# One layer of a hybrid attention encoder on eight cores: forget rows and bias loads issued by ScalarE, gates one tick up, norm work moved in the schedule

**Profile.** The page is one execution under the profiler, slowest core; times in us unless marked ns, Lnnn a source line. Parts: engine busy times, 40 slices in busy tenths (PEclk is TensorE's granted clock), DMA queues, the critical chain, the costliest instruction groups (busy, mean ns, idle before and its releaser), DMA issues. The chain is left out here.

```text
span 652.9 us, 10138 instructions; the slowest of 8 cores (640.4 to 652.9 us)
## 1 busy us (share of the span) xinstructions
PE 588.8 (90%) x3717; PEld 531.8 (81%) x3717; DVE 408.5 (63%) x841; ACT 326.0 (50%) x610; POOL 242.9 (37%) x173
## 2 busy tenths in 40 slices
PE   3398978987999999999979999598999999999995
PEld 2398877877898889988878898487899999987884
DVE  1796597753589499576856346755646666554435
ACT  3135667776675566456444334546544443354301
POOL 1264440474797757857274445208000000000000
PEclk9685898998899999899998999899999999999998
DMA  7999648466777777715352352097745766568101
GB/s 223 337 316 321 186 162 260 146 168 222 242 207 258 232 274 211 226 66 180 98 194 97 103 198 106 0 292 226 256 158 179 244 226 193 164 231 338 41 2 64
DMA packets 46695, 124.79 MB, mean 191 GB/s; under 512 B 3710, under 2 KB 23606, under 8 KB 45494
## 3 DMA queue, kind: packets, MB, share of 16 engines
q1 hardware_dynamic: 46646, 124.15, 58.1%
HBM read 123.02 MB, written 1.11 MB: 190 GB/s over the span
## 5 line engine op out<-in xcount | busy, mean ns | idle before, releaser
L732 POOL TENSOR_TENSOR w_lo<-w_raw,w_hi 128x512 fp32r<-128x512 f32 (+1 forms) x64 | 87.8, 1399 | 117.5 <-ACT w_hi L1056 117.5
L1959 DVE TENSOR_TENSOR o_lo<-o_raw,o_hi 128x3072 fp32r<-128x3072 f32 (+2 forms) x22 | 67.4, 3064 | 34.1 <-ACT o_hi L1861 34.1
L85 PE MATMUL o_bank<-o_hi,in_t_hi 128*128 128x384 f32 (+1 forms) x256 | 84.5, 330 | 3.7 <-DVE in_t_lo L2004 3.0
L87 PE MATMUL o_bank<-o_hi,in_t_lo 128*128 128x384 f32 (+1 forms) x256 | 82.4, 322 | 0.0
L86 PE MATMUL o_bank<-o_lo,in_t_hi 128*128 128x384 f32 (+1 forms) x256 | 82.3, 322 | 0.0
L85 PE MATMUL p_acc<-w_hi,h_halves 128*128 128x264 f32 (+1 forms) x256 | 77.7, 304 | 2.7 <-DVE v_b L1538 2.7
L1861 ACT ACTIVATE o_hi<-o_raw 128x3072 fp32r<-128x3072 f32 (+2 forms) x24 | 61.3, 2557 | 29.2 <-PE o_bank L87 24.7
L87 PE MATMUL p_acc<-w_hi,h_halves 128*128 128x264 f32 (+1 forms) x256 | 74.7, 292 | 0.0
L86 PE MATMUL p_acc<-w_lo,h_halves 128*128 128x264 f32 (+1 forms) x256 | 74.5, 291 | 0.0
L85 PE MATMUL p_acc<-h_halves,w_hi 128*128 128x512 f32 (+1 forms) x184 | 66.2, 360 | 0.3 <-DVE y L1427 0.3
L86 PE MATMUL p_acc<-h_halves,w_hi 128*128 128x512 f32 (+1 forms) x184 | 62.9, 342 | 0.0
(11 more groups left out here) (240 smaller groups left out, 1428.1 us busy)
## 6 DMA issues: line engine op xcount, KB each, us to landing
o_raw<-in_w_gate_up SPq DMA_DIRECT2D x12, 1536.0 KB, 9.0
w_raw<-in_w_pan SPq DMA_DIRECT2D x24, 512.0 KB, 4.5
bias<-nf_rows SPq DMA_DIRECT2D x24, 512.0 KB, 7.1
tokens<-in_w_ada SPq DMA_DIRECT2D x24, 512.0 KB, 6.4
o_raw<-in_w_down SPq DMA_DIRECT2D x7, 1536.0 KB, 7.9
ada<-in_w_ada_mix SPq DMA_DIRECT2D x16, 512.0 KB, 14.4
tokens<-in_x_tok SPq DMA_DIRECT2D x15, 512.0 KB, 8.8
x_half<-in_x_half SPq DMA_DIRECT2D x7, 1024.0 KB, 8.5
```

The costliest lines, as they stand in the source:

```text
L85: nc.tensor.matmul(out, a_hi, b_hi, start=first, stop=False)
L87: return nc.tensor.matmul(out, a_lo, b_hi, start=False, stop=last)
L732: last = nc.gpsimd.tensor_tensor(w_lo[:, slot, rows, 0:w], raw_part(n)[:, rows, :], f32(w_hi[:, slot, rows, 0:w]), ALU.subtract)
L1959: nc.vector.tensor_sub(lo, whole, f32(hi)).then_inc(w_lo, 1)
```

**Old kernel.**

| what | value |
| --- | --- |
| time before, median of 3 runs | 653.5 us (652.2 to 666.0) |
| the profiled execution's own time | 654.6 us |
| its span on the slowest core | 652.9 us |
| spans of the 8 cores | 640.4 to 652.9 us |
| granted TensorE clock, mean of each core | 0.941 to 0.958 |
| TensorE matmul busy | 588.8 us (90%) |
| VectorE busy | 408.5 us (63%) |
| ScalarE busy | 326.0 us (50%) |
| GpSimd busy | 242.9 us (37%) |
| VectorE logits waiting for GpSimd's mask addition | 28.6 us in 9 waits |
| bias read back from memory, issue to landing | 7.1 us (median of 24) |

**Reference program.**

```python
h = rms_norm(x, g_norm_mix[l]) * (1.0 + scale_a) + shift_a
proj = h @ w_in[l]                       # 1024 -> qa, ka, va, qb, kb, vb, f_logit
log_f = jax.nn.log_sigmoid(f_logit + b_forget[l])
ya = swa_sink_attention(qa, ka, va, sinks[l], slopes)
yb = forgetting_attention(qb, kb, vb, log_f)
y = jnp.concatenate([rms_norm(ya, g_grp_a[l]), rms_norm(yb, g_grp_b[l])], axis=-1)
x = x + gate_a * (y @ w_out[l])
h = rms_norm(x, g_norm_ffn[l]) * (1.0 + scale_f) + shift_f
g, u = jnp.split(h @ w_gate_up[l], 2, axis=-1)
x = x + gate_f * ((jax.nn.silu(g) * u) @ w_down[l])
return rms_norm(x, g_final)

# forgetting attention, F = cumsum(log_f):
s = jnp.einsum('bqhd,bshd->bhqs', qb, k) * ATTN_SCALE
s = s + (transpose(Fq)[..., None] - Fk[:, :, None, :])
s = jnp.where(key_pos[None, :] <= q_pos[:, None], s, NEG_INF)
p = softmax(s, axis=-1)
```

**Modification.** The gates of each group of tokens come at tick 5 of the group instead of 6, and with them the store of the forget rows. That store, and the loads of the bias rows that read it back, are issued by ScalarE's queue; SyncE still issues the band loads. The mask has memory of its own instead of a part of a region used before by keys and values of group A, so its first load is at tick 2 without a wait. GpSimd's mask additions stand first in their tick, and a tick earlier for all pairs of heads but the first. The squares of the last four token tiles come two ticks later, the transposes of the last two norms two and four ticks later, the first late loads one tick later. VectorE takes the low half of the last part of the last 256 tokens from GpSimd. Some small statistics tiles now share memory.

```diff
--- before.py
+++ after.py
@@ -224,7 +224,7 @@
             self.slot_free[n] = tick["k", (hs - 3) // 2, 3, (hs - 3) % 2]
 
         self.stats = [None] + [(4 * g, 4) for g in range(NG)]
-        for g, first in {2: base[0] - 1, 3: base[0] + 3, 4: base[0] + 7}.items():
+        for g, first in {2: base[0] - 1, 3: base[0] + 3, 4: base[0] + 9}.items():
             for i in range(4):
                 b = self.stats[g][0] + i
                 extra[first + i].append(("sq", b))
@@ -234,21 +234,21 @@
             extra[first + 4].append(("nw", g))
         for b in range(4, 7):
             loads[b - 2].append(("st", b))
-        self.rt_at = {1: 1, base[0] + 4: 2, base[0] + 9: 3, base[0] + 12: 4}
-
-        self.gates_at = {base[g] + 6: g for g in range(NG)}
+        self.rt_at = {1: 1, base[0] + 4: 2, base[0] + 11: 3, base[0] + 16: 4}
+
+        self.gates_at = {base[g] + 5: g for g in range(NG)}
         for g in range(NG):
             extra[base[g] + 4].append(("fd", g))
-            loads[base[g] + 6].append(("nf", g))
-            loads[base[g] + 6 + 2 * (g == 0)].append(("mask", g))
+            loads[base[g] + 5].append(("nf", g))
+            loads[base[g] + 5 if g else 2].append(("mask", g))
         for u, (kind, g, p, s) in enumerate(self.units):
             if kind == "b" and s == (1 if g < NG // 2 else 0):
-                extra[at[u] - 1].append(("mk", u))
+                extra[at[u] - (2 if p else 1)].insert(0, ("mk", u))
 
         self.LATE = [3, 4, 2]
         NLATE = DT * len(self.LATE)
         self.late_sum_at = {}
-        loads[base[0] + 12].append(("late0", 0))
+        loads[base[0] + 13].append(("late0", 0))
         loads[base[3]].append(("gate_bias", 0))
         for v, first in enumerate((base[0] + 14, base[1] + 7, base[2] + 10)):
             for i in range(DT):
@@ -387,7 +387,7 @@
     k_a = at("k_a", [P, 2, OWN + P], F32R)
     v_a = at("v_a", [P, 3, KVA, 2 * HD], F32R)
     late = at("late_sum", [P, D], offset=a_at)
-    mask = at("mask", [P, GROUP], offset=a_at + D * 4)
+    mask = at("mask", [P, GROUP])
     halves = at("halves", [P, HD])
     upto = at("upto", [P, P])
     nf_sb = at("forget_bias", [HB * 4, P])
@@ -401,7 +401,7 @@
     ss, var, rstd, rt, neg_half, more_half = (at("stat_" + n, [P, 16]) for n in ("sum", "var", "rstd", "tmp", "neg_half", "more_half"))
     least, m_neg, diff, alpha, dn, den = (at("at_" + n, [P, NU, 2]) for n in ("least", "max_neg", "diff", "alpha", "den", "den_run"))
     rden = at("at_inv", [P, NU, 2])
-    y_ss, y_var, y_rstd, y_rt, y_neg_half, y_more_half = (at("y_" + n, [P, 4]) for n in ("sum", "var", "rstd", "tmp", "neg_half", "more_half"))
+    y_ss, y_var, y_rstd, y_rt, y_neg_half, y_more_half = (t[:, 0:4] for t in (ss, var, rstd, rt, neg_half, more_half))
     group_y = lambda i: y[:, plan.EARLY_Y[i] // 2, plan.EARLY_Y[i] % 2 * WA:(plan.EARLY_Y[i] % 2 + 1) * WA]
 
     def y_rows(i):
@@ -634,18 +634,13 @@
                 col = plan.LATE[v] * D
                 sp.dma_start(misc[n % MISC][:, :], a_view[:, t, col:col + D]).then_inc(late_in[n % MISC], 16)
 
-            def load_bias(u):
-                kind, g, j, s = units[u]
+            def load_band(u):
+                _, _, j, s = units[u]
                 if u >= 3:
                     sp.wait_ge(E["l_done"], u - 2)
                 else:
                     sp.wait_ge(E["cols_done"], 4)
-                if kind == "a":
-                    src, dst = d["band"][s, j], bias[u % 3][:, :, 0:2 * P]
-                else:
-                    src, dst = d["nf_rows"][g, 2 * j:2 * j + 2, :].partition_broadcast(P), bias[u % 3][:, :, :]
-                    sp.wait_ge(E["nf_saved"], 64 * (g + 1))
-                sp.dma_start(dst, src).then_inc(bias_in[u % 3], 16)
+                sp.dma_start(bias[u % 3][:, :, 0:2 * P], d["band"][s, j]).then_inc(bias_in[u % 3], 16)
 
             consts = [(upto[:, :], d["upto"]), (halves[:, :], d["halves"]),
                       (b_f[:, :], d["forget_rows"]), (sink[:, :, :].rearrange("p j h -> p (j h)"), d["sink_rows"])]
@@ -689,19 +684,12 @@
                     load_st(item[1])
                 elif item[0] == "raw":
                     load_raw(item[1])
-                elif item[0] == "bias":
-                    load_bias(item[1])
-                elif item[0] == "nf":
-                    g = item[1]
-                    sp.wait_ge(E["nf_ready"], g + 1)
-                    for b in range(4):
-                        sp.dma_start(d["nf_rows"][g, :, b * P:(b + 1) * P], nf_sb[b * HB:(b + 1) * HB, :]).then_inc(E["nf_saved"], 16)
+                elif item[0] == "bias" and units[item[1]][0] == "a":
+                    load_band(item[1])
                 elif item[0] == "mask":
                     g = item[1]
                     if g:
                         sp.wait_ge(E["masked"], 4 * g)
-                    else:
-                        sp.wait_ge(E["p_done"], plan.first_piece[8])
                     sp.dma_start(mask[:, :], d["masks"][g]).then_inc(E["mask_in"], 16)
                 elif item[0] == "late_in":
                     load_late(item[1])
@@ -758,6 +746,8 @@
                     _, n, i = item
                     hh, hl, w = h_parts(n)
                     rows = slice(i * DT // 2, (i + 1) * DT // 2)
+                    if (n, i) == (plan.NH - 1, 1):
+                        continue
                     pool.wait_ge(E["h_hi_slow"], 2 * slow_index(n) + i + 1)
                     for part in (slice(rows.start, rows.start + 2), slice(rows.start + 2, rows.stop)):
                         last = nc.gpsimd.tensor_tensor(hl[:, part, :], xs[n % 2][:, part, :], f32(hh[:, part, :]), ALU.subtract)
@@ -1216,6 +1206,18 @@
                     elif g:
                         act.wait_ge(E["d_ready"], D_AT[u])
                         nc.scalar.activation(alpha[:, u, :], diff[:, u, :], ACT.Exp).then_inc(E["alpha_ready"], 1)
+                elif item[0] == "nf":
+                    g = item[1]
+                    act.wait_ge(E["nf_ready"], g + 1)
+                    for b in range(4):
+                        nc.scalar.dma_start(d["nf_rows"][g, :, b * P:(b + 1) * P], nf_sb[b * HB:(b + 1) * HB, :]).then_inc(E["nf_saved"], 16)
+                elif item[0] == "bias" and units[item[1]][0] == "b":
+                    u = item[1]
+                    _, g, j, _ = units[u]
+                    act.wait_ge(E["l_done"], u - 2)
+                    act.wait_ge(E["nf_saved"], 64 * (g + 1))
+                    nc.scalar.dma_start(bias[u % 3][:, :, :], d["nf_rows"][g, 2 * j:2 * j + 2, :].partition_broadcast(P))\
+                      .then_inc(bias_in[u % 3], 16)
                 elif item[0] == "fa":
                     g = item[1]
                     flat = f_in[:, :, :]
@@ -1489,6 +1491,12 @@
                     g = item[1]
                     dve.wait_ge(E["job_done"], A["rt", g] + 1)
                     keep_rows(g, acc[A["rt", g] % NACC]).then_inc(E["job_free"], 1)
+                elif item == ("hl", plan.NH - 1, 1):
+                    n = plan.NH - 1
+                    hh, hl, w = h_parts(n)
+                    rows = slice(DT // 2, DT)
+                    dve.wait_ge(E["h_hi_slow"], 2 * slow_index(n) + 2)
+                    nc.vector.tensor_sub(hl[:, rows, :], xs[n % 2][:, rows, :], f32(hh[:, rows, :])).then_inc(E["h_lo_slow"], 1)
                 elif item[0] == "nw":
                     newton(item[1])
                 elif item[0] == "yw":
```

**Outcome.** New time over old: 1.0118, so slower.

| what | before | changed |
| --- | --- | --- |
| median of this comparison, 4 runs each | 658.6 us (652.2 to 666.0) | 661.9 us (660.6 to 663.4) |
| ratio of the executions compared | | 1.0118 (95%: 1.0083 to 1.0154) |
| profiled execution: span of the slowest core | 652.9 us | 658.8 us |
| profiled execution: spans of the 8 cores | 640.4 to 652.9 us | 634.7 to 658.8 us |
| profiled execution: mean granted clock of each core | 0.941 to 0.958 | 0.912 to 0.958 |

The change came out 1.2% slower. The ratio leaves executions out as disturbed where one die is slower than the other; three of the changed kernel were kept although two or four of their cores ran at a mean clock of 0.907 to 0.917, and the two kept of the kernel before took 652.2 and 653.5 us, near its undisturbed profiled one.

A forecast was written before the change was run, and what follows sets the result against it. The prediction took TensorE to bound the stage changed. From 653.5 us it took 12.4 us (gaps 3.7 + 3.8 + 1.5, clock 3.4) and added 2.5 us for ScalarE's waits: 643.6 us, stated as 643.5, range 634 to 654 us.

The forecast's parts named there:

- The gaps, 3.7 + 3.8 + 1.5 us: TensorE's waits at 342, 162 and 145.8 us: the first two go, the third shrinks by one or two us.
- The clock behind the gaps, 3.4 us: Granted clock of 0.83 for 20 us behind each of two large gaps: half of 6.8 us lost comes back.
- ScalarE as issuer, 2.5 us lost: ScalarE waits for landed forget rows once per group, up to 5.2 us; with tighter gates, 2.5 us reaches the time.
- The feared case: Strongest way to the other side: ScalarE's stalls hold up its evictions in full, 4 x 5.2 = 20.8 us, giving 662 us.

The follow-up runs named there:

- nearly the same program: Changed kernel with three TensorE pauses put back as idle instructions, nearly all seemingly dropped; two of 5 executions unheld (646.9 and 649.3 us), three held (659.1 to 671.9 us).

**Why the prediction was wrong.**

It said 643.5 us (634 to 654) and faster; 661.9 us was measured, with a ratio of 1.0118 (1.0083 to 1.0154).

**The step that failed.** The forecast summed only what the schedule does, and took for granted that the granted clock could lose only by TensorE's own pauses. The main cause of the measured outcome is a hold that isn't the change's doing: for about 159 us a pair of neighbouring cores (a held pair) runs at a granted clock of 0.81, which costs each of them 15 us, and the slowest core sets the time. The sign of the result is thus luck of the draw. A second step failed apart from that, in the sum itself: which part of the change closes which gap of TensorE, and what opens in its place (below). In all six executions of the changed kernel whose cores were recorded in that comparison, the four timed ones among them, some pair was held; two of the four times of the kernel before, 652.2 and 653.5 us, are as low as only executions without a hold were, and the ratio set held executions against those. Repeated in two more sessions beside the kernel before, the unaltered changed kernel took 647.1 to 649.0 us in five executions without a held core, and the kernel before 651.7 to 657.7 us in four. The hold is no more frequent in the changed kernel: 12 of 17 executions against 14 of 18, and 6 of 11 against 14 of 18 in the sessions that had both. By core, the change saves 6.6 us without a hold (646.3 to 639.7 us) and 5.9 us with one (660.8 to 654.9 us).

**The range.** Its lower part and its middle were right for one of the two kinds of execution. The other was in sight: one of the three times of the kernel before was 666.0 us, 12.5 us over its median. Taken as a kind of its own, it would have given a second time at 643.6 + 12.5 = 656 us, above the stated range.

**The gaps, 3.7 + 3.8 + 1.5 us.** Three waits of TensorE between 140 and 345 us were to go: one behind GpSimd's mask addition by doing the addition earlier, one for the last norm's transpose by doing that later, and a part of one behind the first bias load by earlier gates. All three went. For the first the mechanism was right: 3.84 us on every core before, none after. The other two were put down to the wrong parts of the change. With the norm work and the first late loads put back at their former ticks and the gates kept early, the wait at 146 us returned (3.2 to 3.6 us on four cores), while that for the norm transpose, up to 5.6 us before, stayed under 1 us.

The size was off as well, and mostly because the sum had no term for waits that open in place of those closed. The three waits were 8.1 us on average over the eight cores, near the 9 us counted. Yet TensorE stood idle 10.8 us on average between 120 and 380 us before the change and 6.7 us in a profiled execution of the changed kernel without a held core: only 4.1 us came back. The other 4 us went into other waits, for VectorE between 200 and 240 us (2.8 us instead of 1.3), ahead of a product at about 183 us (1.1 instead of 0.1), for ScalarE's exponentials (0.9, none before) and for VectorE at about 173 us (0.7 instead of 0.1).

**The clock behind the gaps, 3.4 us.** Right in size: the granted clock was low behind long waits of TensorE and rose with their going. The mean of the eight cores in the same stretch went from 0.975 to 0.989, which is 260 x 0.014 = 3.6 us.

**ScalarE as issuer, 2.5 us lost.** Right in size. With the rows and loads issued by SyncE and all else kept, executions without a held core took 643.0 to 646.7 us and unheld cores were 2.1 us faster. How it is lost stays open: TensorE stood idle 6.7 us on average with ScalarE issuing and 4.9 us with SyncE, but the wait of VectorE for late bias rows, 4.73 us at one place, is nearly as long with SyncE issuing on several cores. ScalarE itself stood still once behind its bias loads, for 1.1 to 2.0 us. The feared case, ScalarE held up for 5.2 us in each of four groups, 20.8 us, came nowhere; that it would have given 662 us, next to the measured 661.9, is chance.

So for a core that isn't held the sum should have been 4.1 + 3.6 = 7.7 us gained by TensorE in that stretch, ScalarE's loss included, where 9.9 us were forecast. The mean spans of these two profiled executions differ by 7.6 us (647.7 and 640.1), those of all unheld cores by 6.6 us.

**What to carry to other kernels.**

List the cores first, and sort executions by whether any core has a lower mean clock than its like; compare like with like, or compare core by core, before reading a cause into a ratio. Read a gap on all cores before its length goes into a sum: the wait for the norm transpose was 1.4 us on one core and 5.6 us on another. Expect other waits to open where one is closed: here they took half of 8 us. And put one part of a change back at a time to learn which part closed which gap.

**What the runs showed of the hardware.**

The hold was not expected. It has a length of its own: 204 to 362 us on cores 6 and 7 of the first profiled execution, 127 to 286 us on cores 0 and 1 of the same one, and 127 to 287 us on cores 4 and 5 in a profiled execution of nearly the same program. Of the five held pairs in the profiled executions four were taken at 127 to 129 us, and each hold lasted 159 us. Measured from each core's own start, both cores of a pair are taken and let go within about 1 us of each other. In the profiled execution of the second session core 0 of the changed kernel was let go and taken again (windows):

```profile
129.00:131.00 2.00, 2.00 (x9) 1.64 (x9) 1.77 (x7) 1.78 (x4) 2.00 (x3) 0.81 0.91 256
286.00:288.00 2.00, 2.00 (x11) 1.38 (x10) 1.97 (x8) 1.94 (x6) 0.00 (x0) 0.82 0.04 8
288.00:290.00 2.00, 2.00 (x11) 1.65 (x10) 1.87 (x9) 0.99 (x2) 1.88 (x2) 1.00 0.00 0
290.00:296.00 6.00, 5.66 (x37) 4.72 (x36) 2.35 (x5) 2.10 (x6) 6.00 (x6) 1.00 0.55 187
296.00:298.00 2.00, 2.00 (x19) 1.70 (x17) 1.18 (x5) 1.17 (x3) 2.00 (x2) 0.95 0.28 101
298.00:300.00 2.00, 2.00 (x10) 1.43 (x7) 2.00 (x7) 1.96 (x4) 1.03 (x2) 0.81 0.36 117
```

Nine microseconds at full clock, then a second hold that ends at 457 us, again 159 us long. That core took 665.1 us with a mean clock of 0.873.

The Trainium skill, page "TensorE: Matmul & The Clock Gate", Part 1: The HAM clock gate, tells of a peak-current limiter that grants 13 of 16 clock pulses, 0.81, in all-core matmul kernels. This case's trace agrees with that level. The page has it take the whole die and last while the load lasts. Here it took two of four cores of a die, while the other two ran at 0.97 and 1.00 between 130 and 280 us and got through more matmuls (1,014 and 1,062 against 971 and 968), and let them go after 159 us with TensorE still busy; and in 5 of 17 executions of the changed kernel, with all eight cores at work, no core was held. What makes a hold start stays open: with SyncE issuing it came in only 2 of 10 executions, but the kernel before, which issues in the same way, had it in 14 of 18.
